# Attention stages of a two-block transformer kernel: from the eighth stage on, the weight products that fill the stages are issued two at a time in every second stage

## What was changed

Up to stage 7 nothing changes. From stage 8 on an even stage issues no filler, and the odd stage behind it issues both, its predecessor's first. The same matmuls are issued, in another order; nothing changes on ACT, DVE, POOL and SP.

```diff
                         elif e % 2:
                             values_pair(e)
-                    filler(s)
+                    if s < C_MAPS:
+                        filler(s)
+                    elif s % 2:
+                        filler(s - 1)
+                        filler(s)
```

## The computation

```python
for layer in range(DEPTH):                      # 2 layers
    h = rmsnorm(x, ln1_g[layer])
    proj = h @ w_in[layer]
    qa, ka, va, cq, ckv, kr, qc, kc, vc = jnp.split(proj, split_idx, axis=-1)
    out_a = mixer_dilated(qa, ka, va, cos64, sin64)              # 6 heads of 64
    out_b = mixer_mla(cq, ckv, kr, ...)                          # 6 heads, queries and keys of 96
    out_c = mixer_diff(qc, kc, vc, lam_params, ...)              # 4 heads, 2 softmax maps each
    mixed = jnp.concatenate([out_a, out_b, out_c], axis=-1)
    x = x + mixed @ w_o[layer]
    u = rmsnorm(x, ln2_g[layer]) @ w_up[layer]
    x = x + jnp.square(jax.nn.relu(u)) @ w_down[layer]
```

## Baseline

| | |
|---|---|
| median of 3 runs | 1951.71 us (1951.41 to 1953.28) |
| the profiled execution | 1951.41 us, its span 1949.6 us |
| PE busy | 1922.8 us, 99% of the span |
| DVE busy | 1289.7 us, 66% |
| ACT busy | 980.0 us, 50% |
| stages 8 to 23, first layer | 74.50 to 124.65 us, 50.15 us |
| stages 8 to 23, second layer | 376.00 to 426.15 us, 50.15 us |

### Profiler output for the unedited kernel

One profiled execution on the slowest core, in us unless ns is written; L12 is line 12 of the kernel. 1 busy time (PEld: TensorE's weight loads), 2 busy tenths in 40 slices (PEclk: granted clock), 3 DMA queues, 4 the chain that ended last, 5 costly groups with the idle time before them and its releaser, 6 DMA issues.

```text
span 1949.6 us, 25643 instructions
## 1 busy us (share of the span) xinstructions
PE 1922.8 (99%) x10425; PEld 1614.0 (83%) x10425; DVE 1289.7 (66%) x1682; ACT 980.0 (50%) x1287; POOL 69.6 (4%) x108
## 2 busy tenths in 40 slices
PE   8999999999999999999999999999999999999998
PEld 7878888878887887888888888889888888788887
DVE  6967666966666665586669666566765667557664
ACT  6655445755444444454456654454544454345443
POOL 0100000100000000001000000000000000000000
PEclk9999999999999999999999999999999999999999
DMA  7426654436654763466643376545565555455651
GB/s 255 151 87 219 193 193 144 156 109 200 190 186 133 246 205 130 141 217 194 194 143 128 117 230 194 192 137 194 191 211 184 190 203 192 148 159 191 192 187 61
DMA packets 196277, 340.52 MB, mean 175 GB/s; under 512 B 5749, under 2 KB 127105, under 8 KB 196160
## 3 DMA queue, kind: packets, MB, share of 16 engines
q1 hardware_dynamic: 194272, 332.00, 52.1%
q10 hardware_dynamic: 1888, 6.89, 1.0%
HBM read 337.81 MB, written 1.05 MB: 174 GB/s over the span
## 4 chain that ended last, share of the span: by engine, by line
PE 90%; DVE 5%; ACT 2%; issue 1%; POOL 0%; DVEq 0%; ACTq 0%
PE ps L586 20%; PE ps L588 20%; PE ps L587 20%; PE ps L724 14%; PE ps L722 8%; PE ps L721 2%; PE ps L1153 1%; PE ps L608 1%; PE ps L1099 1%; DVE arena L2087 0%; PE ps L866 0%; PE ps L893 0%; DVE x_res L1876 0%; PE ps L1114 0%; PE ps L1079 0%
## 5 line engine op out<-in xcount | busy, mean ns | idle before, releaser
L1814 DVE TENSOR_TENSOR w_lo<-w_raw,w_hi 128x2048 fp32r<-128x2048 f32 x299 | 689.8, 2311 | 255.5 <-ACT w_hi L1285 254.9
L1285 ACT ACTIVATE w_hi<-w_raw 128x2048 fp32r<-128x2048 f32 x301 | 574.1, 1912 | 103.9 <-PE ps L588 87.2
L724 PE MATMUL ps<-xT,w_hi 128*128 128x512 f32 x1176 | 419.5, 396 | 0.0
L586 PE MATMUL ps<-w_hi,u_h 128*128 128x512 f32 (+1 forms) x1032 | 404.3, 392 | 3.1 <-DVE u_l L2237 1.1
L588 PE MATMUL ps<-w_hi,u_l 128*128 128x512 f32 (+1 forms) x1032 | 399.4, 387 | 0.0
L587 PE MATMUL ps<-w_lo,u_h 128*128 128x512 f32 (+1 forms) x1032 | 399.2, 387 | 0.0
L722 PE MATMUL ps<-xT,w_lo 128*128 128x256 f32 x1344 | 347.4, 279 | 0.0
L586 PE MATMUL ps<-w_hi,xT 128*128 128x512 f32 (+2 forms) x712 | 273.3, 384 | 4.1 <-DVE xT L1888 2.9
L588 PE MATMUL ps<-w_hi,xT 128*128 128x512 f32 (+2 forms) x712 | 267.7, 376 | 0.0
L587 PE MATMUL ps<-w_lo,xT 128*128 128x512 f32 (+2 forms) x712 | 267.4, 376 | 0.0
L722 PEld LDWEIGHTS ps<-xT,w_lo 128*128 128x128 f32 x1344 | 253.4, 189 | 13.6
(11 more groups left out here) (245 smaller groups left out, 1829.1 us busy)
## 6 DMA issues: line engine op xcount, KB each, us to landing
w_raw<-mlp_w_dram SPq DMA_DIRECT2D x128, 1024.0 KB, 5.4
w_raw<-ret_w_in_dram SPq DMA_DIRECT2D x48, 1024.0 KB, 5.2
w_raw<-w_up_dram SPq DMA_DIRECT2D x32, 1024.0 KB, 5.6
w_raw<-w_down_dram SPq DMA_DIRECT2D x32, 1024.0 KB, 4.7
w_raw<-w_in_dram SPq DMA_DIRECT2D x16, 1024.0 KB, 5.2
w_raw<-ret_w_out_dram SPq DMA_DIRECT2D x16, 1024.0 KB, 4.8
w_raw<-cf_w_pw_dram SPq DMA_DIRECT2D x12, 1024.0 KB, 5.3
w_raw<-sc_w_in_dram SPq DMA_DIRECT2D x12, 1024.0 KB, 5.2
```

The lines of the kernel that those rows point to most:

```text
L586: pe.matmul(dst, lh, rh, start=start, stop=False)
L724: ins = pe.matmul(ps[:, bank, :], w_hi[:, slot, wsl], both, start=False, stop=kc == KC - 1)
L1285: act.activation(w_hi[:, slot, :], w_raw[:, slot, :], ACT.Copy).then_inc(hi_ready[slot], 1)
L1814: tt(w_lo[:, slot, :], w_raw[:, slot, :], w_hi[:, slot, :].bitcast(F32), ALU.subtract).then_inc(lo_ready[slot], 1)
```

## A guess before measuring

PE was taken to bound the kernel, busy 49.93 of 50.15 us a layer. New waits less savings summed to 4.2 us a layer, 8.4 for two, giving 1960.1; predicted 1960.0 us, range 1956 to 1965.

## Measured

The edit hardly moved the run time (+0.45%).

| | before | changed |
|---|---|---|
| median | 1951.82 us (1951.41 to 1953.28, 4 runs) | 1961.47 us (1961.08 to 1961.53, 4 runs) |
| ratio, with 95% interval | | 1.0045 [1.0033, 1.0057] |
| span of the profiled execution | 1949.6 us | 1959.3 us |
| stages 8 to 23, first and second layer | 50.15, 50.15 us | 54.90, 54.91 us |

A forecast was written before the change was run, and what follows sets the result against it.

The forecast's parts named there:

- Releases take about 0.06 us: At every crossing back to PE: the time from DVE's or ACT's end to PE's start, about 0.06 us.
- the first two terms: Stages 8 to 11 and 12/13: scores wait for DVE's maxima, +1.06 and +1.23 us a layer.
- the 1.07 us of the copy: Stages 20 to 23: start of transposes through ACT's copy to release; in 22/23 set against 0.42, wait 0.65, term +0.48.
- I take 0: Transposes of probabilities directly ahead of other fp32 work: 0 to 0.17 us at up to 8 junctions a layer, taken as 0.
- The term of stages 16 and 17: Scores of map 16 wait for ACT's copy of the block: new wait 0.7 us, +0.3 a layer after savings.
- T + 2.4: Stage 17's scores: T is the even stage's first matmul start; PE arrives about T + 1.7, then waits 0.7 us.
- today's wait: Stages 16 and 17 of the kernel before: PE's 0.22 us wait for a block's copy, subtracted from the new wait.
- hidden anyway: Rival, stages 8 to 23: waits under 2 us a layer, no measurable change, 1951.7 to 1955.3 us; chance 0.07.
- faster: Rival, stages 8 to 23: merging saves 0.9 us a layer and today's wait may go, 1949.2 us; chance 0.02.
- The clock falls: Rival: granted clock drops to 1.2 GHz between double fillers; pair 12/13 alone +6 us, 1966, all pairs +46; chance 0.09.
- The 7.8 us of the convolution section: Evidence against the clock rival: 7.8 us of small fp32 matmuls and transposes there ran at granted clock 1.00.

The follow-up runs named there:

- moving the merge: Against the kernel before, both fillers of each pair issued in the even stage from stage 8 on: 1951.89 us, stages 8 to 23 49.98 us.
- the experiment with the later half tile: Against the changed kernel, DVE's half tile of stage 11 moved to stage 12, behind the maxima of map 11: 1959.57 us.
- The experiment with four fillers: Against the kernel before, four fillers together in every fourth stage (11, 15, 19, 23), none in the three ahead of it: 1983.34 us.
- the last experiment: Both fillers in the even stage, only from stage 14 on: 1950.37 us (11 runs) against 1951.78 (15 runs of the kernel before), ratio 0.9991.

## Afterwards

### Why the prediction was right, term by term

A pair is measured from the first matmul of its even stage to that of the next pair's; all in us a layer.

| stages | before | changed | more | forecast |
|---|---|---|---|---|
| 8 to 11 | 12.78 | 14.00 | 1.22 | 1.06 |
| 12, 13 | 6.69 | 8.10 | 1.41 | 1.23 |
| 14, 15 | 7.05 | 7.16 | 0.11 | 0.07 |
| 16, 17 | 7.22 | 7.37 | 0.15 | 0.3 |
| 18, 19 | 6.96 | 7.32 | 0.36 | 0.33 |
| 20, 21 | 5.34 | 6.18 | 0.84 | 0.72 |
| 22, 23 | 4.11 | 4.77 | 0.66 | 0.48 |
| sum | 50.15 | 54.90 | 4.75 | 4.2 |

The mechanism held in each pair. That the crossing and not the merge costs was shown by moving the merge (49.98 us) and by the dose (none, half, whole filler left: 54.90, 51.49, 50.15). That the largest wait is DVE's order was shown by taking one instruction out of it. That nothing later takes the loss up was seen in the spans.

The sum was 1.1 us too small over both layers (8.4 forecast, 9.5 measured), 0.56 a layer. The distances of starts in the two kernels say where. PE in the changed kernel, and the instructions of DVE and ACT that release it:

```profile
84.16 0.46 PE L865 MATMUL ps<-arena 96*128 96x128 f32 x2 [0.54 <-DVE st L2091]
84.45 0.60 PE L866 MATMUL ps<-arena 96*128 96x256 f32 x2
...
119.56 0.55 PE L893 MATMUL ps<-ident,arena 128*128 128x128 f32 x3
120.78 0.52 PE L893 MATMUL ps<-ident,arena 128*128 128x128 f32 x3 [0.67 <-ACT arena L1495]
...
124.89 0.49 PE L893 MATMUL ps<-ident,arena 128*128 128x128 f32 x3
126.01 0.87 PE L917 MATMUL ps<-arena 128*64 128x256 f32 x8 [0.63 <-ACT arena L1495]
```

```profile
83.92 0.08 DVE L2091 DVE_READ_ACCUMULATOR2_ANT st<- 128x1 f32 x1
```

```profile
120.14 0.49 ACT L1495 ACTIVATE arena<-ps 128x384 f32<-128x384 f32 x1 [2.81 <-PE ps L893]
```

First, "Releases take about 0.06 us (DVE or ACT end to PE start)". From the end of the maxima to PE's scores the runs show 91.93 - 91.78 = 0.15 us, 84.16 - 84.00 = 0.16, and 90.66 - 90.51 = 0.15 in the experiment with the later half tile. ACT's copy releases the transposes of stage 21 after 120.78 - 120.63 = 0.15 too. The 0.06 came from one release, that of stage 17 in the kernel before, and was carried over to all. The missing 0.09 stands in each of the terms of stages 8 to 11, 12/13, 14/15, 18/19 and 20/21.

Second, the restart. After these waits the first matmul of scores on 96 rows takes 84.45 - 84.16 = 0.29 us to the next one (0.30 in stage 13), against 87.94 - 87.71 = 0.23 without a wait. The forecast has nothing for it; it is the rest, about 0.07, of what the first two terms lack.

Third, the stages 22 and 23, the largest miss with 0.18. The forecast sets the 1.07 us of the copy against 0.42, the distance from transposes to values. But in the kernel before the transposes of stage 22 stand ahead of a filler and cost 0.25. From them to the values it is now 126.01 - 124.89 = 1.12, so 0.87 are new and not 0.65; the larger saving of the merge takes back only 0.04. The 0.17 between 0.25 and 0.42 is the junction of which I wrote "I take 0". At the other junctions 0 was right, for the reason given there: the transposed probabilities of stage 12 now take 90.18 - 89.85 = 0.33 us to the next transposes, 0.08 more than to a filler, but PE waits for the maxima right behind them, and so it does in every pair.

The term of stages 16 and 17 was too large by 0.15. The wait itself was forecast well: the scores start at T + 2.37, with T + 2.4 in the forecast. But today's wait, which falls away, was worth 0.30 and not the listed 0.22: from the start of `filler(16)` to the scores it is 104.59 - 102.73 = 1.86 us in the kernel before, and 111.48 - 109.92 = 1.56 in stage 18, where nothing is waited for. What is left in each term is below 0.1. So the nearness of the two sums is partly luck in this one term: without its error of the other sign the forecast would have been 0.7 us a layer short.

Of the rivals, "hidden anyway" and "faster" are ruled out for this change. "The clock falls" didn't happen here: in stages 12 and 13, with 14 transposes among their matmuls, PE had 5.12 us at 78% busy and kept its clock (next window, changed kernel). The experiment with four fillers shows that the danger was real. It doesn't show how far off it was, since one stretch of 7.34 us at 78% lost the clock there and one of 10.54 us at 68% kept it.

```profile
88.76:93.88 5.12, 3.97 (x32) 3.06 (x30) 4.45 (x11) 3.58 (x10) 0.00 (x0) 1.00 0.01 3
```

### What to carry to other kernels

Independent work on the bound engine is worth having where it covers a round trip to another engine, and only up to that trip's length. So before moving such work, take the time from one dependent instruction to the next on the bound engine without it, and set it against the other engine's queue up to the release, everything that stands ahead of the wanted instruction included. If work is to be gathered, leave it between the two dependent instructions that have the least work of their own between them, here in the even stage, which has no values. The gain from a merge is small: about 0.12 us each in this kernel.

### What I had not expected of the hardware

The clock's fall with four fillers came while PE was still issuing small fp32 matmuls in between waits: it was 61% busy over 80 to 82 us, idle over 82 to 83, in which the clock fell, and then ran the next stage's small matmuls and half of the first filler at 0.50 [windows above]. No wait up to there was longer than 1.13 us. What decides it stays open. Neither the length nor the busy share of the stretch does by itself, as stages 12 to 15 of the same execution show. The 7.8 us of the convolution section that kept 1.00 are no counterpart: PE was 94% busy, and only 8 of its 233 matmuls there are transposes. And the order of PE's work isn't all of it: in the run with only stages 12 and 13 merged the clock was at half for 3 us in a part that the kernel before ran at 1.00. Such falls may also be behind the scatter of the whole-program times. Of the 15 runs of the kernel before in the last experiment, the four from 1952.91 to 1954.76 us have a mean granted clock of 0.998, all others (1951.13 to 1952.28) 0.999 or 1.000.

The time from another engine's end to PE's next matmul isn't one figure in these kernels: 0.14 to 0.16 us from DVE's maxima to the scores, 0.06 from DVE's normalisation to the transposes of probabilities (four fillers), and from ACT's copies 0.15 to the transposes of stage 21, 0.10 to the values of stage 23, 0.11 to the scores of stage 17 in the changed kernel and 0.06 in the one before. So it doesn't go by the engine that releases. What sets it wasn't tried.
